# Attention of a hybrid decoder block: output products moved one step behind the scores

### Which function is being tuned?

```python
h = rms_norm(x, norm_g)
q, k, v, z_a, u, vb, z_b, g_a, g_b = split(h @ w_in)          # D = 1024, S = 4096, B = 4
# per head (8) and map m (2), head width 64, values of 128:
s = q_m @ k_m.T * 64 ** -0.5 - slope * distance, causal
a = softmax(s_0) - lam * softmax(s_1)
o = a @ v
y_a = rms_norm(o, subln_g) * (1 - lam_init) * silu(z_a)
y_b = spatial_gating(gelu(u), gelu(vb), ...) * silu(z_b)
x = x + (sigmoid(g_a) * (y_a @ w_a) + sigmoid(g_b) * (y_b @ w_b)) @ w_out
return rms_norm(x, final_g)
```

### What does the change do?

In the round of step n TensorE now runs the scores of step n + 1, the quanta, and then the output products of step n - 1, with no exception where a unit begins. The masked block of a step is the last of that step's own output products; before, it was the first of the next step's. Every step now counts on the semaphore for output products, and VectorE's copies of finished outputs are moved one round back. The planning of quanta gives 0.8 us more room to the step that follows the first step of each group of 512 queries. A step is now a list of pieces, and every list has one piece. The weight loads issued in the last head go out at every step, not at every second.

```diff
+def masked_pieces(step):
+
+    return [x for x in step[1] if not x[1] and x[4] >= 0]
+
+
+def open_blocks(step):
+
+    return [(x, k) for x in step[1] for k in range((x[3] - x[2]) // 128) if k or x[1] or x[4] < 0]
...
     total = 8 * NZ if p + 1 == NH else NQUANTA
-    pe = [0.67 * (s[4] - s[3]) / 512 for s in steps]
+    pe = [0.67 * sum(x[3] - x[2] for x in s[1]) / 512 for s in steps]
     act = [sum(0.18 + 0.00167 * (b - a) for a, b, _ in segments(HEADS[p], s)) for s in steps]
     want = [act[min(n + 1, len(steps) - 1)] - pe[n] for n in range(len(steps))]
+
+    for n in range(1, len(steps)):
+        if steps[n - 1][0] != (steps[n - 2][0] if n > 1 else -1):
+            want[n] += 0.8
     low, high = 0.0, 60.0
...
+        WORK = [[(x, k) for x, k in open_blocks(s)] + [(x, 0) for x in masked_pieces(s)] for _, s in STEPS]
...
-                if i_d >= 0 and not which:
+                for j, which, c0, c1, i_d, off in masked_pieces(step):
                     e.wait_ge(s_exp, n + 1)
-                    blk = P[n % NP][:, :, c0:c0 + 128]
+                    blk = P[n % NP][:, :, off:off + 128]
...
             def qk(n):
-                p, (G, j, which, c0, c1, i_d) = STEPS[n]
-                bi = NOWN * which + j
+                p, (G, pieces) = STEPS[n]
                 if n == 0:
                     e.wait_ge(s_pea, NPROJ)
                 elif n == FIRST[p]:
                     e.wait_ge(s_pev, evicted(p, 11))
                 if n >= 2:
                     e.wait_ge(s_exp, n - 1)
...
             def pv(n):
-                p, (G, j, which, c0, c1, i_d) = STEPS[n]
+                p = STEPS[n][0]
                 if n == 0:
                     e.wait_ge(s_vones, 2)
                 elif n == FIRST[p]:
                     e.wait_ge(s_vones, 4)
                     e.wait_ge(s_pev, evicted(p, 19))
-
-                if which and i_d >= 0:
-                    e.wait_ge(s_mask, MASKED[n])
-                    mm = pv_block(n - 1, i_d)
-                if PVS[n + 1] > PVS[n]:
-                    e.wait_ge(s_exp, n + 1)
-                for i in range(c0 // 128, c1 // 128):
-                    if which or i != i_d:
-                        mm = pv_block(n, i)
-                if PVS[n + 1] > PVS[n]:
-                    mm.then_inc(s_pv, 1)
+                waited = None
+                for piece, k in WORK[n]:
+                    masked = k == 0 and not piece[1] and piece[4] >= 0
+                    if masked != waited:
+                        if masked:
+                            e.wait_ge(s_mask, MASKED[n + 1])
+                        else:
+                            e.wait_ge(s_exp, n + 1)
+                        waited = masked
+                    mm = pv_block(n, piece, k)
+                mm.then_inc(s_pv, 1)
 
...
                 if n + 1 < NSTEPS:
                     qk(n + 1)
                 quanta = range(DONE[n - 1] if n > FIRST[p] else 0, DONE[n])
-
-                late = len(quanta) and quanta[0] % 8 == 0
-                if late:
-                    pv(n)
                 for k in quanta:
                     quantum(p + 1, k)
-                if not late:
-                    pv(n)
+
+                if n:
+                    pv(n - 1)
+            pv(NSTEPS - 1)
...
                 if n >= NP:
-
-                    e.wait_ge(s_pv, PVS[n - NP + 2])
+                    e.wait_ge(s_pv, n - NP + 1)
...
+            def output(n):
+
+                g = group_of(n)
+                for ob in range(3):
+                    if LAST_IN[g, ob] == n:
+                        while piece[0] < NPIECES:
+                            finalize(g - 1, piece[0])
+                            piece[0] += 1
+                        out_copy(g, ob, n)
+
             for n in range(NSTEPS):
                 p = STEPS[n][0]
-                g = group_of(n)
                 for u in range(DONE[n - 1] // 8 if n > FIRST[p] else 0, DONE[n] // 8):
                     proj_evict(p + 1, u)
 
-                for ob in range(3):
-                    if LAST_IN[g, ob] == n:
-                        while piece < NPIECES:
-                            finalize(g - 1, piece)
-                            piece += 1
-                        out_copy(g, ob, n)
-                if piece < NPIECES:
-                    finalize(g - 1, piece)
-                    piece += 1
-                if LAST_IN[g, 2] == n:
-                    piece = 0
-            while piece < NPIECES:
-                finalize(NH * 4 - 1, piece)
-                piece += 1
+                if n:
+                    output(n - 1)
+                if piece[0] < NPIECES:
+                    finalize(group_of(n - 1) - 1, piece[0])
+                    piece[0] += 1
```

More of the change, by code:

```diff
@@ L51, in head_steps @@
         s0 = 4 * G
+        bins = []
         for j in range(max(0, s0 - (W - 1)), s0 + 4):
@@ L57, in head_steps @@
             for which in range(2):
-                steps.append((G, j, which, (lo - s0) * 128, (hi - s0 + 1) * 128, j - s0 if j >= s0 else -1))
+                bins.append([(j, which, (lo - s0) * 128, (hi - s0 + 1) * 128, j - s0 if j >= s0 else -1)])
+        for b in bins:
+            pieces, off = [], 0
+            for x in b:
+                pieces.append(x + (off,))
+                off += x[3] - x[2]
+            steps.append((G, pieces))
     return steps
@@ L71, in segments @@
 def segments(h, step):
-    G, j, which, c0, c1, i_d = step
+    G, pieces = step
     g = GRAIN[h]
-    cuts = {c0, c1} | set(range(c0 - c0 % g + g, c1, g))
-    if which and i_d >= 0:
-        cuts |= {min(c0 + 128, c1)}
-    cuts = sorted(cuts)
     out = []
[L81 to L84, removed]
-    return out
+    for j, which, c0, c1, i_d, off in pieces:
+        cuts = {c0, c1} | set(range(c0 - c0 % g + g, c1, g))
+        if which and i_d >= 0:
+            cuts |= {min(c0 + 128, c1)}
+        cuts = sorted(cuts)
+        for a, b in zip(cuts, cuts[1:]):
+            block = 4 * G + -(-b // g) * g // 128 - 1
+            kind = 2 if which and i_d >= 0 and a < c0 + 128 else which
+            out.append((off + a - c0, off + b - c0, bias_column(h, kind, block - j)))
+    return out
+def masked_pieces(step):
+    return [x for x in step[1] if not x[1] and x[4] >= 0]
+def open_blocks(step):
+    return [(x, k) for x in step[1] for k in range((x[3] - x[2]) // 128) if k or x[1] or x[4] < 0]
 def quanta_of(p):
@@ L336, in build_nc @@
         NSTEPS = len(STEPS)
-        MASKED = [sum(1 for _, s in STEPS[:n] if s[5] >= 0 and not s[2]) for n in range(NSTEPS + 1)]
-        PVS = [sum(1 for _, s in STEPS[:n] if s[5] < 0 or s[2] or s[4] - s[3] > 128) for n in range(NSTEPS + 1)]
+        MASKED = [sum(len(masked_pieces(s)) for _, s in STEPS[:n]) for n in range(NSTEPS + 1)]
+        WORK = [[(x, k) for x, k in open_blocks(s)] + [(x, 0) for x in masked_pieces(s)] for _, s in STEPS]
         def group_of(n):
@@ L347, in build_nc @@
         LAST_IN = {}
-        for n, (p, (G, j, which, c0, c1, i_d)) in enumerate(STEPS):
-            for i in range(c0 // 128, c1 // 128):
+        for n, work in enumerate(WORK):
+            for (j, which, c0, c1, i_d, off), k in work:
                 for m in range(2):
-                    ob = (2 * i + m) // 3
-                    LAST_IN[4 * p + G, ob] = n
+                    LAST_IN[group_of(n), (2 * (c0 // 128 + k) + m) // 3] = n
         USE = psum_uses()
@@ L491, in pool_program @@
             step_weights = 0
-            for n, (p, (G, j, which, c0, c1, i_d)) in enumerate(STEPS):
+            for n, (p, step) in enumerate(STEPS):
                 if n == FIRST[p] and p == 5:
@@ L503, in pool_program @@
                     pair_weights(p // 2 + 1)
-                if i_d >= 0 and not which:
+                for j, which, c0, c1, i_d, off in masked_pieces(step):
                     e.wait_ge(s_exp, n + 1)
-                    blk = P[n % NP][:, :, c0:c0 + 128]
+                    blk = P[n % NP][:, :, off:off + 128]
                     e.tensor_tensor(out=blk, in0=blk, in1=trim[:, :].unsqueeze(1).to_broadcast([128, 2, 128]),
                                     op=ALU.mult).then_inc(s_mask, 1)
-                if p == NH - 1 and step_weights < 8 and not which:
+                if p == NH - 1 and step_weights < 8:
                     if step_weights == 0:
@@ L594, in qk, with pv_block @@
                     e.wait_ge(s_exp, n - 1)
[L595 to L598, removed]
+                for j, which, c0, c1, i_d, off in pieces:
+                    bi = NOWN * which + j
+                    for m in range(2):
+                        S = bank(2 * (n % 2) + m)
+                        mm = e.matmul(S[:, off:off + c1 - c0], lhsT=KT[p % 2][64 * m:64 * m + 64, bi * 128:(bi + 1) * 128],
+                                      rhs=QT[p % 2][64 * m:64 * m + 64, G * 512 + c0:G * 512 + c1], start=True,
+                                      stop=True)
                 mm.then_inc(s_qk, 1)
             begun = set()
```

(44 more changed lines are left out.)

### What does the profiler show before the change?

The page is one execution under the profiler, slowest core; times in us unless marked ns, Lnnn a source line. Parts: engine busy times, 40 slices in busy tenths (PEclk is TensorE's granted clock), DMA queues, the critical chain, the costliest instruction groups (busy, mean ns, idle before and its releaser), DMA issues.

```text
span 1317.7 us, 27313 instructions; the slowest of 8 cores (1307.6 to 1317.7 us)
## 1 busy us (share of the span) xinstructions
PE 1227.8 (93%) x9886; PEld 678.6 (51%) x9886; DVE 566.5 (43%) x1016; ACT 711.3 (54%) x1133; POOL 139.9 (11%) x189
## 2 busy tenths in 40 slices
PE   1879999999999999998998999999999999999997
PEld 1555575575565566465474644444555444444443
DVE  3863224324223323433435468941357321233367
ACT  4867787777777777676665564353333211111144
POOL 1021001102101002002011151010000000101000
PEclk9999999999999999999999999999999999999999
DMA  8972000004000003002000081242262205355024
GB/s 233 313 122 29 1 2 1 1 2 49 1 2 1 2 2 39 12 2 34 1 2 1 2 105 26 33 65 33 33 161 33 48 1 65 101 91 64 1 81 176
DMA packets 69392, 64.87 MB, mean 49 GB/s; under 512 B 6032, under 2 KB 58640, under 8 KB 69264
## 3 DMA queue, kind: packets, MB, share of 16 engines
q0 software_dynamic: 52000, 25.43, 15.8%
q1 hardware_dynamic: 17264, 37.70, 8.8%
HBM read 80.16 MB, written 8.39 MB: 67 GB/s over the span
## 4 chain that ended last, share of the span: by engine, by line
PE 81%; ACT 6%; DVE 5%; issue 4%; SPq 2%; DMA 1%; POOL 0%; DVEq 0%; ACTq 0%; POOLq 0%
PE psall L671 29%; PE psall L613 13%; PE psall L575 12%; PE psall L597 9%; PE psall L581 9%; ACT sb_P L811 5%; PE psall L739 4%; PE psall L688 3%; SPq L419 1%; DMA sb_xt<-x 1%; PE psall L554 1%; DVE sb_KT L914 1%; PE psall L714 1%; DVE sb_fo L924 1%; PE psall L704 1%
## 5 line engine op out<-in xcount | busy, mean ns | idle before, releaser
L811 ACT ACTIVATE sb_P<-psall,sb_bias 128x256 bf16<-128x256 f32 (+3 forms) x696 | 500.0, 749 | 207.5 <-PE psall L597 202.1
L613 PE MATMUL psall<-sb_V,sb_P 128*128 128x130 bf16 x3192 | 271.8, 220 | 34.0 <-ACT sb_P L811 23.3
L671 PE MATMUL psall<-sb_hT_own,sb_wh 128*128 128x512 bf16 x1208 | 283.4, 383 | 0.0
L613 PEld LDWEIGHTS psall<-sb_V,sb_P 128*128 128x128 bf16 x3192 | 206.6, 98 | 116.4 <-issue 71.2
L671 PEld LDWEIGHTS psall<-sb_hT_own,sb_wh 128*128 128x128 bf16 x1208 | 117.2, 99 | 134.7 <-issue 13.4
L597 PE MATMUL psall<-sb_QT,sb_KT 64*128 64x512 bf16 (+3 forms) x1060 | 178.8, 334 | 0.8 <-ACT sb_V L777 0.8
L843 ACT ACTIVATE sb_tA<-psall 128x512 bf16<-128x512 f32 x96 | 57.2, 597 | 224.7 <-PE psall L671 221.1
L575 PE MATMUL psall<-sb_hT_own,sb_wqkv 128*128 128x512 bf16 x512 | 148.8, 391 | 5.7 <-DVE sb_KT L914 4.6
L507 POOL TENSOR_TENSOR sb_P<-sb_P,sb_trim 128x256 bf16<-128x256 bf16 x128 | 89.4, 698 | 606.2 <-ACT sb_P L811 606.1
L917 DVE CAST sb_V<-psall 128x512 bf16<-128x512 f32 x56 | 38.7, 692 | 162.0 <-PE psall L581 161.7
L597 PEld LDWEIGHTS psall<-sb_QT,sb_KT 64*128 64x128 bf16 x1060 | 50.7, 92 | 90.4 <-issue 47.1
(11 more groups left out here) (126 smaller groups left out, 1005.7 us busy)
## 6 DMA issues: line engine op xcount, KB each, us to landing
sb_xt<-x SPq DMA_DIRECT2D x32, 512.0 KB, 9.4
sb_wh<-w_in POOLq DMA_DIRECT2D x24, 512.0 KB, 9.4
sb_wqkv<-w_in POOLq DMA_DIRECT2D x11, 512.0 KB, 11.2
sb_o_n<-x SPq DMA_DIRECT2D x8, 512.0 KB, 10.9
sb_YA<-x SPq DMA_DIRECT2D x8, 512.0 KB, 10.2
out<-sb_o_n SPq DMA_DIRECT2D x16, 256.0 KB, 2.1
out<-sb_YA SPq DMA_DIRECT2D x16, 256.0 KB, 2.2
sb_wh<-w_a POOLq DMA_DIRECT2D x4, 512.0 KB, 7.6
```

The costliest lines, as they stand in the source:

```text
L613: mm = e.matmul(reg, lhsT=P[n % NP][:, m, i * 128:(i + 1) * 128], rhs=V[p % 2][:, NOWN * which + j, :], start=first, stop=False, skip_grou ...
L671: mm = e.matmul(bank(b), lhsT=wt[:, dc, c4 * 128:(c4 + 1) * 128], rhs=srcT[:, dc, tg * 512:(tg + 1) * 512], start=(dc == 0), stop=(dc == 7))
L811: ex = e.activation(out=P[n % NP][:, :, a:b], in_=S[:, :, a:b], func=AF.Exp, scale=0.125, bias=bias[:, col:col + 1])
```

### How long did it take before?

| what | value |
|---|---|
| time, median of 3 runs | 1311.74 us (1311.47 to 1311.97) |
| profiled execution, its own time | 1318.71 us |
| its span on the slowest core | 1317.7 us |
| TensorE busy | 1227.8 us, 93% of the span |
| ScalarE busy | 711.3 us, 54% |
| VectorE busy | 566.5 us, 43% |
| TensorE busy from 300 to 400 us | 95.08 us |
| ScalarE busy from 300 to 400 us | 75.83 us |
| chain that ended last | PE 81%, ACT 6%, DVE 5%, issue 4% |

### What happened to the run time?

New time over old: 1.0025, so close to no change.

The changed kernel takes 1315.94 us (median of 11 runs), against 1312.9 us (median of 11) for the kernel before beside it: a ratio of 1.0025, with a 95% interval from 1.0015 to 1.0035. It is a little slower. Runs in which one die ran at a lowered clock (two of the kernel before and one of the changed kernel) are left out of every ratio here.

The account below looks back on a forecast made before the run. The prediction took TensorE to set the pace in attention, its idle time there deciding the end. New bank waits of 34 us less 28 us saved made 6 us slower: 1318 us, between 1303 and 1330.

Parts of the forecast that it names:

- 34 us of new waits for the bank: Attention, where units begin in bank 7: each of 149 units would start 0.23 us late, 34 us in all.
- 28 us of waits saved: TensorE in attention: waits for the exponential and partly for output copies vanish, 24 us, plus perhaps 4 too short to show.
- the ten that the forecast allowed each: The new waits and the saving in attention were each called uncertain by some ten us.
- TensorE's idle time in attention sets the end: Attention from 300 us on: TensorE, busy 95.08 of 100 us against ScalarE's 75.83, sets the pace; its idle time can move the end.
- a unit beginning behind one set of products and one of scores starts 0.23 us late: Bank 7 between units: TensorE ready at 374.85, unit begins at 375.08 after the cast and 0.15 us release, 0.23 us late.
- the narrow steps: Narrow steps in attention hide less of the cast, but the old order already stalls there; the two were set off, adding nothing.
- waits too short to show: TensorE waits in attention too short to show in the profile: perhaps 4 us more saved.
- the 3.3 us of waits for the copies: TensorE's waits for copies of finished outputs, 3.3 us: larger quanta batches behind a group's first step would cover part.
- The way to the other side: Bank 7 release by VectorE quicker, long exponential waits gone: 0.1 us lost per unit, 15 us, about 1299 us; faster had 0.30.

### Why was the prediction right, and where its terms were off?

The main cause: letting the output products lag by one step frees TensorE from waiting for ScalarE's exponential, but the same change removed the rule that ran output products ahead of the quanta (the pieces in which the next head's projections are dealt out) where a unit of eight quanta begins. TensorE now waits instead for VectorE to empty bank 7, the one PSUM bank that all units go through. The trace shows 22.7 us of waits for the exponential becoming 1.2 us, and 6.6 us of waits for the casts that empty the bank becoming 49.6 us. The runs settle it (ratios to the kernel before; the extra room is the 0.8 us that the plan of quanta gives a group's second step):

| output products | ahead of the quanta where a unit begins | always behind the quanta |
|---|---|---|
| of the same step | 1 (the kernel before) | 1.0053 (1.0037 to 1.0069) |
| of the step before, with extra room | 0.980 (0.9778 to 0.9821) | 1.0025 (1.0015 to 1.0035), the change |
| of the step before, without extra room | 0.9855 (0.9832 to 0.9878) | about 1.006 (two runs) |

Taking the rule away costs 0.5% without the lag and 2.2 points with it, and the lag is worth something only where the rule is kept: 2.0% with the extra room in the plan, 1.45% without it.

The forecast was 6 us slower, from 34 us of new waits for the bank less 28 us of waits saved; 3.0 us were measured (1312.9 to 1315.94). Counted by the spacing of starts, the new waits were 51 us and the saving 47 us: the terms were 17 and 19 us too small, more than the ten that the forecast allowed each, and the errors cancelled. That the sum came out so close is largely luck.

The table shows where the time went on core 3, from the first output product to the last. It takes the time from the start of each matmul to the start of the next one, less the commonest such spacing of its kind without a wait (0.057 us for an output product, 0.056 and 0.216 us for a projection matmul of 128 and 512 columns, 0.16 to 0.32 us for a pair of scores by width, and 0.10 us more for the others where scores follow); what is over is lost. The columns are in us; the losses that they leave out lie between quanta and at the other changes from one kind to the next:

| kernel | lost between scores and output products | lost inside output products | lost before quanta | lost in all | this stretch |
|---|---|---|---|---|---|
| before | 34.0 | 15.4 | 15.6 | 73.4 | 705.7 |
| the change | 0.1 | 2.7 | 66.4 | 76.7 | 707.1 |
| the change with the rule put back | 1.9 | 4.3 | 32.3 | 45.3 | 675.7 |
| before, without the rule | 0.0 | 3.0 | 69.4 | 81.8 | 713.5 |

In all four, the stretch less what is lost is between 630 and 632 us, so these losses account for the differences. Point by point:

- That TensorE's idle time in attention sets the end was right: the length of attention follows what TensorE loses there, down to 675.7 us, and a time of 1287 us, where the lag and the rule are both in.
- That a unit beginning behind one set of products and one of scores starts 0.23 us late in a full step was right: 0.24 us in the changed kernel's timeline, where TensorE is through with the scores at 378.14 us and the new unit starts at 378.38. On core 3, 50 of the 80 waits behind full-width scores lose just that. The sum over 149 units was too small, 34 us against 49.6 us of recorded waits, or 66.4 - 15.6 = 51 us by the table. The step that failed is the one that set off the narrow steps, which hide less of the cast, against what the old order already lost in them: the 80 waits behind full-width scores lost 30 us and the 70 behind narrower ones 36 us, 0.5 us each, while the old order had lost 6.6 us by its recorded waits for casts and 15.6 us by the table. One part that had not been seen at all is the end of a group, where VectorE copies finished outputs ahead of the cast. This is core 3 of the changed kernel, its timeline at such a place (L596 is the quanta, L619 the scores, L946 the output copies, L936 the cast):

```profile
414.46 0.60 PE L596 MATMUL psall<-sb_hT_own,sb_wqkv 128*128 128x512 bf16 x2
...
414.98 1.03 DVE L946 COPY sb_fo<-psall 128x390 f32<-128x390 f32 x2 [0.17 <-DVE sb_ss_all L976]
...
415.11 0.39 PE L619 MATMUL psall<-sb_QT,sb_KT 64*128 64x512 bf16 x2
415.93 0.68 DVE L936 CAST sb_KT<-psall 128x512 bf16<-128x512 f32 x1
...
416.76 1.02 PE L596 MATMUL psall<-sb_hT_own,sb_wqkv 128*128 128x512 bf16 x4 [1.26 <-DVE sb_KT L936]
```

A unit's last quanta start at 414.46, but the two output copies hold VectorE from 414.98 to 416.01 and the cast ends at 416.61. The new unit begins at 416.76, with 1.26 us recorded as idle; the longest such wait in attention is 2.0 us. Seven such places lost over 1 us each on this core, 10 us in all; the kernel before had two, 3.6 us.

- The saving was sized too small as well. The forecast took the recorded waits, 22.7 us for the exponential, and added a little for the copies and for waits too short to show. Adding only recorded waits would give about 43 us of new waits less some 25 us saved, 18 us slower. Yet on core 3 the time from the first output product to the last one differs by only 1.5 us: 705.7 us before (95.3 to 801.0) and 707.1 us after (94.8 to 802.0). Recorded idle time understates the waits, for the modelled end of a matmul hides the first part of each and a short one shows as no idle time at all. By the table the kernel before lost 34.0 us between scores and output products and 15.4 us inside the output products (4.9 us of these for the exponential, 4.2 us for the copies, most of the rest in small pieces without a recorded releaser), where the changed kernel lost 2.8 us: a saving of 47 us, not 28. The sum is 3.3 us more lost in all. Some 2 us of matmuls less lie between the two ends, which leaves the 1.5 us of core 3. The rest of the 3.0 us between the medians is not settled. The granted clock may hold some of it: over attention it is 0.99 on the cores before and 1.00 after.
- The extra room in the plan was thought to cover part of the 3.3 us of waits for the copies. Without it alone the kernel took 1321.19 and 1324.01 us, so it is worth some 5 us in the changed kernel, and by the trace it is the waits for the casts of K that it lowers (28.0 us without it, 23.2 us with it). How it does so was not tried.
- The way to the other side that the forecast named, a quicker release by VectorE than by ScalarE, does not exist here: from the end of the cast at 378.23 to the next quanta at 378.38 is 0.15 us, as from the end of an exponential to its products before the change.

The Trainium skill, Perfetto Trace Analysis, section "Matmuls", says that independent matmul groups should rotate through different PSUM banks so that emptying one overlaps the next group. The traces agree by the opposite case: with one bank for all units there are 49.6 us of waits, unless other matmuls of more than about 1.1 us stand between two units; no run gave the units a second bank. The Trainium skill, Perfetto Trace Analysis, section "Identifying the Most-Contended Engine", says that the busy share of matmuls is not a good measure of how close a kernel is to its roofline. Here, too, it says little: on core 3 busy time fell by 14.6 us (1222.2 to 1207.6 us) while the time rose by 3 us.

### What carries over to other kernels?

Before an order of work is changed, list every buffer that is used over and over without a second copy, and count what stands between its last use and its next; an exception in the order that looks like clutter may be what covers that turnaround. Two waits that are covered by the same piece of work have to be treated together: moving the work from the one to the other changes little, and covering both, here by a step of lag with the exception kept and some extra room in the plan, brought 2%. And take a loss from the distance between starts, not from idle time alone.

### What did the runs show of the hardware?

- The turnaround of the one PSUM bank from the start of the other matmuls behind a unit to the first matmul of the next is 1.11 us (377.27 to 378.38 in the changed kernel): 0.27 us until the cast starts, 0.69 us for 512 columns of f32 to bf16, 0.15 us until TensorE starts again.
- Going over to the scores, which use 64 rows, costs about 0.1 us: eight projection matmuls of 128 columns take 0.54 us when scores follow (374.41 to 374.95 in the kernel with lag and exception) and 0.46 us when output products follow (375.27 to 375.73).
